# First attention: high and low values beside each other in one weight, two products a tile

### What is the reference?

```python
s = jnp.einsum('bnqkgd,bnskd->bnkgqs', q, kb).astype(jnp.float32) * (HD ** -0.5)
...
p = jnp.exp(logits - m)
probs = p / (jnp.sum(p, axis=-1, keepdims=True) + jnp.exp(sink - m))
o = jnp.einsum('bnkgqs,bnskd->bnqkgd', probs.astype(vb.dtype), vb)
return o.reshape(B_, T, SWA_HEADS * HD) @ w_o
```

### What was edited?

The two value weights are now one for each value head instead of one high and one low: the weight of head `kv` holds its high features beside its low ones, with 64 zeros at the outer side. With one window of 128 columns of it the high probabilities are multiplied by high and low values at once, with another the low probabilities by the high values and the zeros. A tile takes two products of 128x512 instead of three. High by high and high by low of one head now stand in opposite halves of the bank's partitions and have to be added, and since a head fills the whole bank, the two heads take turns: the second head's first tile starts the bank anew and waits until the first head's halves are added, and the next step waits for the second head's. For each head ScalarE copies the half with the low products out into `aSum` (64x512, to the partitions of the other half; `aSum` lies over `aL`), and VectorE adds the other half from the bank. After both, ScalarE makes the high part from `aSum`, behind the next tiles' high parts, and GpSimd makes the low part.

```diff
--- before.py
+++ after.py
@@ -571,6 +571,7 @@
         hm = sb("hm", [KC, SEQ], A_R + 64 * KB)
         aH = sb("aH", [KC, SEQ], A_R + 96 * KB, F32R)
         aL = sb("aL", [KC, SEQ], A_R + 128 * KB, F32R)
+        aSum = sb("aSum", [KC, SEQ], A_R + 128 * KB)
         RX = A_R + 160 * KB
         kH = sb("kH", [SEQ], RX, F32R)
         kL = sb("kL", [SEQ], RX + 4 * KB, F32R)
@@ -626,8 +627,8 @@
             pool.memset(inv_d[:], 1.0 / D).then_inc(consts_set, 1)
             pool.memset(eps[:], EPS).then_inc(consts_set, 1)
             pool.wait_ge(consts_set, 3)
-            pool.memset(vz1H[:, :, 64:P].bitcast(F32), 0.0).then_inc(vz1_zero, 1)
-            pool.memset(vz1L[:, :, 64:P].bitcast(F32), 0.0).then_inc(vz1_zero, 1)
+            pool.memset(vz1H[:, :, 0:64].bitcast(F32), 0.0).then_inc(vz1_zero, 1)
+            pool.memset(vz1L[:, :, P:P + 64].bitcast(F32), 0.0).then_inc(vz1_zero, 1)
 
         QKV_RAW = 9
         QKV_JOBS = [(v, ti) for group, ti in ((0, 0), (0, 1), (3, 1), (3, 0)) for v in range(group, group + 3)]
@@ -873,13 +874,13 @@
 
 
         ATTENTION_STEPS = ("s_done", "s_free", "t_done", "p_hi", "p_lo", "pv_done", "o_hi", "neg_ready", "exp_done",
-                           "den_ready", "rden_ready", "normed0", "normed1", "v_done", "v_hi", "v_lo", "step1")
+                           "den_ready", "rden_ready", "normed0", "normed1", "v_done", "v_hi", "v_lo", "step1", "shifted", "added")
         attention_sems = {v: sem("attention_" + v) for v in ATTENTION_STEPS}
         attention_counts = dict.fromkeys(ATTENTION_STEPS, 0)
 
         def mixed_attention(name, steps, X, pairs, t_tiles, chunks, heads, W, QH, QL, KH, KL, vzH, vzL, in1, sink_of, logits,
                             pT, vsrc, vblocks, bulk, pace, gate=None, chain_max=False, zeroed=None, waits=(), out_lows=None,
-                            q_ready=None, factor=lambda st: 1.0, rings=(2, 2, 4, (2, 3, 4)), vz_free=None):
+                            q_ready=None, factor=lambda st: 1.0, rings=(2, 2, 4, (2, 3, 4)), vz_free=None, sums=None):
 
 
 
@@ -890,11 +891,12 @@
             T_RING = 2
             S_RING, T_BANK, O_BANK, V_BANKS = rings
             (s_done, s_free, t_done, p_hi, p_lo, pv_done, o_hi, neg_ready, exp_done,
-             den_ready, rden_ready, normed0, normed1, v_done, v_hi, v_lo, step1) = (attention_sems[v] for v in ATTENTION_STEPS)
+             den_ready, rden_ready, normed0, normed1, v_done, v_hi, v_lo, step1, shifted, added) = (attention_sems[v]
+                                                                                                   for v in ATTENTION_STEPS)
             before = dict(attention_counts)
             o_lo = out_lows or sem(name + "_o_lo")
             vz_zero = zeroed or sem(name + "_vz_zero")
-            gated, shifted, added = (sem(name + "_" + v) for v in ("gated", "shifted", "added")) if gate else (None,) * 3
+            gated = sem(name + "_gated") if gate else None
             N, nslots = len(steps), len(pT)
             heads_all = 8 if chain_max else 16
             tidx = [0]
@@ -905,7 +907,8 @@
             for what, k in (("s_done", 2 * NP * N), ("s_free", 2 * NP * N), ("t_done", tidx[-1]), ("p_hi", tidx[-1]),
                             ("p_lo", tidx[-1]), ("pv_done", tidx[-1]), ("o_hi", N), ("neg_ready", N), ("exp_done", N),
                             ("den_ready", N), ("rden_ready", N), ("normed0", N), ("normed1", N), ("v_done", values_),
-                            ("v_hi", 2 * values_), ("v_lo", values_), ("step1", N)):
+                            ("v_hi", 2 * values_), ("v_lo", values_), ("step1", N),
+                            ("shifted", N if gate else 2 * N), ("added", N if gate else 2 * N)):
                 attention_counts[what] += k
             bulk_pe, bulk_act, bulk_dve, bulk_sp, bulk_urgent = bulk
 
@@ -917,7 +920,9 @@
                     if k < N and x in at:
                         slot.pair = at.index(x)
                     if k >= 2:
-                        slot.turns = [(k - 2, y) for y in (2 * x, 2 * x + 1) if y < len(t_tiles(steps[k - 2]))]
+                        tiles = len(t_tiles(steps[k - 2]))
+                        per = -(-tiles // X)
+                        slot.turns = [(k - 2, y) for y in range(per * x, min(per * x + per, tiles))]
                     if 1 <= k <= N:
                         per = -(-heads // (X - 1))
                         slot.exps = range(min(per * x, heads), min(per * x + per, heads))
@@ -940,6 +945,18 @@
                 tiles = weighed(i)
                 return tiles[-1][0] if tiles and tiles[-1][1] == len(t_tiles(steps[tiles[-1][0]])) - 1 else None
 
+            def tile_kv(k):
+
+                return [mults[0][0] for vb, off, hss, mults in t_tiles(steps[k])]
+
+            def kv_end(k, kv):
+
+                return len(tile_kv(k)) - tile_kv(k)[::-1].index(kv)
+
+            def halves_ended(i):
+
+                return [(k, kv) for k, x in weighed(i) for kv in range(2) if x + 1 == kv_end(k, kv)]
+
             MX, MX2, NEG, ES, SUM = range(5)
             mx = MX2 if chain_max else MX
 
@@ -953,26 +970,31 @@
 
             def v_high(kv, b, n):
 
-                return (vzH, vzL)[kv][:, b:b + n, 64:P] if gate else vzH[:, b:b + n, P * kv:P * kv + 64]
+                return (vzH, vzL)[kv][:, b:b + n, 64:P]
 
             def v_low(kv, b, n):
 
-                return (vzH, vzL)[kv][:, b:b + n, P * (1 - kv):P * (1 - kv) + 64] if gate else vzL[:, b:b + n, P * kv:P * kv + 64]
+                return (vzH, vzL)[kv][:, b:b + n, P * (1 - kv):P * (1 - kv) + 64]
 
             def o_bank(k):
                 c0, nc_ = chunks(steps[k])
                 return banks[:, O_BANK, (c0 % 4) * P:(c0 % 4 + nc_) * P]
 
-            def o_src(k):
-                return gate["tmp"] if gate else o_bank(k).rearrange("p (c q) -> p c q", q=P)
-
             def o_dst(a, k):
                 c0, nc_ = chunks(steps[k])
                 return a[:, c0:c0 + nc_, steps[k][0] * P:steps[k][0] * P + P]
 
+            def o_sum(k):
+
+                return gate["tmp"] if gate else o_dst(sums, k)
+
+            def o_rows(k, rows):
+
+                return o_bank(k)[rows].rearrange("p (c q) -> p c q", q=P)
+
             def out_low(eng, k):
                 eng.wait_ge(o_hi, before["o_hi"] + k + 1)
-                eng.tensor_tensor(o_dst(QL, k), o_src(k), o_dst(QH, k).bitcast(F32), ALU.subtract).then_inc(o_lo, 1)
+                eng.tensor_tensor(o_dst(QL, k), o_sum(k), o_dst(QH, k).bitcast(F32), ALU.subtract).then_inc(o_lo, 1)
 
             def att_sp(sp):
                 fill = Filler(bulk_sp(sp))
@@ -1044,21 +1066,18 @@
                     g = tidx[k] + x
                     vb, off, hss, mults = t_tiles(steps[k])[x]
                     if x == 0 and gate and k >= 2:
-                        pe.wait_ge(added, k - 1)
-                    if x == 0 and not gate and k >= 1:
-                        pe.wait_ge(o_lo, k)
+                        pe.wait_ge(added, before["added"] + k - 1)
+                    kvs = tile_kv(k)
+                    if not gate and kvs.index(kvs[x]) == x and 2 * k + kvs[x]:
+                        pe.wait_ge(added, before["added"] + 2 * k + kvs[x])
                     pe.wait_ge(p_lo, before["p_lo"] + g + 1)
                     tH, tL = pT[g % nslots]
                     for y, (kv, c0, c1) in enumerate(mults):
-                        f = slice(64 * kv, 64 * kv + P)
-                        if gate:
-                            pe.matmul(o_half(k, kv), (vzH, vzL)[kv][:, vb, 64 * (1 - kv):64 * (1 - kv) + P], tH[:, c0:c1],
-                                      start=x == 0 and y == 0, stop=False)
-                            m = pe.matmul(o_half(k, kv), (vzH, vzL)[kv][:, vb, f], tL[:, c0:c1], start=False,
-                                          stop=x == len(t_tiles(steps[k])) - 1 and y == len(mults) - 1)
-                            continue
-                        _, m = mm3(pe, o_bank(k), vzH[:, vb, f], vzL[:, vb, f], tH[:, c0:c1], tL[:, c0:c1],
-                                   x == 0 and y == 0, x == len(t_tiles(steps[k])) - 1 and y == len(mults) - 1)
+                        first = y == 0 and (x == 0 if gate else kvs.index(kv) == x)
+                        last = y == len(mults) - 1 and x + 1 == (len(kvs) if gate else kv_end(k, kv))
+                        out = o_half(k, kv) if gate else o_bank(k)
+                        pe.matmul(out, (vzH, vzL)[kv][:, vb, 64 * (1 - kv):64 * (1 - kv) + P], tH[:, c0:c1], start=first, stop=False)
+                        m = pe.matmul(out, (vzH, vzL)[kv][:, vb, 64 * kv:64 * kv + P], tL[:, c0:c1], start=False, stop=last)
                     m.then_inc(pv_done, 1)
 
                 for sm, val in waits:
@@ -1144,6 +1163,12 @@
                         m = dve.tensor_scalar(src, src, stat[:, SUM, k % 3, hs:hs + 1], None, ALU.mult)
                     m.then_inc(normed0, 1)
 
+                def add_half(k, kv):
+
```

(36 more changed lines are left out.)

### What does the profiler show before the change?

One profiled execution on the slowest core, in us unless ns is written; L12 is line 12 of the kernel. 1 busy time (PEld: TensorE's weight loads), 2 busy tenths in 40 slices (PEclk: granted clock), 3 DMA queues, 4 the chain that ended last, 5 costly groups with the idle time before them and its releaser, 6 DMA issues.

```text
span 1993.5 us, 26690 instructions
## 1 busy us (share of the span) xinstructions
PE 1942.4 (97%) x9834; PEld 1606.6 (81%) x9834; DVE 1489.0 (75%) x2589; ACT 905.3 (45%) x1731; POOL 323.3 (16%) x278
## 2 busy tenths in 40 slices
PE   8999999999999999999999999999999999999997
PEld 6777787888887788877788888888878777888785
DVE  7778877678888988878889998684366266777734
ACT  6456644655556443333532243662253245555532
POOL 0043433233431000000200001200020012222200
PEclk9999999999999999999999999999999999999998
DMA  4195951465665554444231156233122310111312
GB/s 167 62 240 170 261 132 43 174 200 174 197 205 176 161 169 154 150 154 148 59 132 43 32 149 163 96 121 148 43 110 74 101 35 27 41 28 43 122 43 95
DMA packets 78801, 241.30 MB, mean 121 GB/s; under 512 B 9296, under 2 KB 22096, under 8 KB 74704
## 3 DMA queue, kind: packets, MB, share of 16 engines
q1 hardware_dynamic: 72096, 192.12, 29.3%
q0 software_dynamic: 4272, 38.75, 8.0%
q10 hardware_dynamic: 2304, 8.73, 1.1%
HBM read 195.57 MB, written 68.16 MB: 132 GB/s over the span
## 4 chain that ended last, share of the span: by engine, by line
PE 87%; DVE 7%; ACT 3%; issue 2%; DMA 1%; POOL 0%; SPq 0%; DVEq 0%; ACTq 0%; POOLq 0%
PE banks L177 26%; PE banks L178 26%; PE banks L179 26%; PE banks L1039 3%; PE banks L1022 3%; PE banks L1055 1%; ACT logits L1232 1%; PE banks L1057 1%; DVE wL L172 1%; DVE mod_junk L2228 1%; DVE logits L1108 1%; PE banks L356 1%; DVE xo L3484 0%; DMA raw<-in_wstream 0%; DVE hm L2248 0%
## 5 line engine op out<-in xcount | busy, mean ns | idle before, releaser
L177 PE MATMUL banks<-u2H,wH 128*128 128x512 f32 (+1 forms) x704 | 261.2, 371 | 6.1 <-POOL u2L L439 2.6
L178 PE MATMUL banks<-u2L,wH 128*128 128x512 f32 (+1 forms) x704 | 256.8, 365 | 0.0
L179 PE MATMUL banks<-u2H,wL 128*128 128x512 f32 (+1 forms) x704 | 256.5, 364 | 0.0
L172 DVE TENSOR_TENSOR wL<-raw,wH 128x1024 fp32r<-128x1024 f32 x101 | 125.5, 1243 | 81.2 <-ACT wH L167 81.0
L1263 POOL TENSOR_SCALAR logits<-logits,stat 128x256 f32<-128x256 f32 (+3 forms) x96 | 120.8, 1288 | 305.7 <-DVE stat L1138 305.6
L2641 DVE SCALAR_TENSOR_TENSOR conv_out<-conv_in,par,conv_out 128x1295 f32<-128x1295 f32 x108 | 162.7, 1564 | 0.6
L177 PEld LDWEIGHTS banks<-u2H,wH 128*128 128x128 f32 x704 | 133.6, 190 | 29.4 <-issue 5.7
L179 PEld LDWEIGHTS banks<-u2H,wL 128*128 128x128 f32 x704 | 133.5, 190 | 21.3
L178 PEld LDWEIGHTS banks<-u2L,wH 128*128 128x128 f32 x704 | 133.7, 190 | 20.2 <-issue 0.2
L167 ACT CAST wH<-raw 128x1024 fp32r<-128x1024 f32 x101 | 105.8, 1048 | 80.5 <-DMA raw<-in_wstream 78.4
L177 PE MATMUL banks<-kpH,formH 128*128 128x512 f32 x336 | 132.7, 395 | 5.3 <-DVE hm L2248 3.4
(11 more groups left out here) (435 smaller groups left out, 5141.5 us busy)
## 6 DMA issues: line engine op xcount, KB each, us to landing
raw<-in_wstream SPq DMA_DIRECT2D x101, 512.0 KB, 3.6
mod_w<-in_mod_w SPq DMA_DIRECT2D x48, 512.0 KB, 4.1
hidden_scratch<-hid SPq DMA_DIRECT2D x64, 256.0 KB, 3.5
sraw<-in_sstream SPq DMA_DIRECT2D x28, 512.0 KB, 6.0
sums_scratch<-in_sblocks POOLq DMA_DIRECT2D x12, 1024.0 KB, 11.5
kpR<-hidden_scratch SPq DMA_DIRECT2D x24, 512.0 KB, 5.3
formR<-sums_scratch SPq DMA_DIRECT2D x28, 256.0 KB, 2.7
side_sum<-side_tap POOLq DMA_DIRECT2D x11, 647.5 KB, 5.4
```

Of the source, the lines that this page charges most:

```text
L172: eng.tensor_tensor(wL[:, u % R, :], raw[:, u % R, :], wH[:, u % R, :].bitcast(F32), ALU.subtract)\
L177: first = pe.matmul(out, aH, bH, start=start, stop=False, skip_group_check=more)
L178: pe.matmul(out, aH, bL, start=False, stop=False, skip_group_check=more)
L179: return first, pe.matmul(out, aL, bH, start=False, stop=stop, skip_group_check=more)
```

### How long did it take before?

| what | before |
|---|---|
| median of three runs | 1999.0 us |
| the profiled execution's own time | 1995.34 us |
| its span | 1993.5 us |
| granted TensorE clock, mean | 0.994 |
| TensorE (PE) busy | 1942.4 us, 97% |
| VectorE (DVE) busy | 1489.0 us, 75% |
| ScalarE (ACT) busy | 905.3 us, 45% |
| GpSimd (POOL) busy | 323.3 us, 16% |
| transposes, high and low parts of the first attention's tiles | from 103.8 to about 288 us of the span |
| share of TensorE in the chain that ended last | 87% |

### What was expected?

The prediction took TensorE to set the pace in the attention: 13.6 us of products saved, less 3.5 us of waits and 2 us at the attention's end, about 8 us gained, giving 1991 us, between 1985 and 1998 us.

### Faster or slower?

Slower: a run takes 0.63% more time than it did.

The changed kernel takes 2010.0 us (median of four runs, 2007.89 to 2014.54) against 1998.2 us for the kernel before beside it: ratio 1.0063, 95% interval 1.0046 to 1.0079. It is slower by 12.6 us. The profiled execution spans 2009.0 us; TensorE is busy 1938.1 us of it, VectorE 1511.5, ScalarE 927.5, GpSimd 344.3.

What follows compares the result with a forecast made beforehand.

Steps and rivals of the forecast that it cites:

- The saving of 60 products, 13.6 us: In the attention's 60 tiles, one 128x512 product fewer each on TensorE, 0.227 us apiece: 13.6 us, the most to gain.
- GpSimd's subtractions "also with room": In the attention, GpSimd takes 16 subtractions at about 1.5 us each, 24 us, and has room for them.
- "95% busy" and 3 to 4 us of waits: From 150 to 300 us VectorE holds about 131 us of work, TensorE about 137; TensorE waits 3 to 4 us for low parts.
- the way named for a slower kernel: VectorE sets the pace; some 30 slots end 0.6 us later, 18 us lost against 13.6; about 2003 us; chance of slower 0.08.
- 2 us more at the end of the attention: Output projection waits for copy, addition, high part and GpSimd's subtraction: about 3.3 us of work instead of 1.3, 2 us more.
- Additions at 0.68 us, copies at 0.58 us: In the attention, VectorE gets 32 additions over 64x512 at 0.68 us each, ScalarE 32 copies at about 0.58 us, 18.6 us.

### Why was the prediction wrong?

The forecast was 1991 us, between 1985 and 1998: 8 us gained. The kernel takes 2010.0 us, 12.6 us slower than before by the ratio, so 20.6 us are to be explained.

**The main cause.** In the attention TensorE no longer sets the pace by itself: from 150 to 300 us it is idle for 16.3 us instead of 1.4, mostly until VectorE has made an addition and the tiles' low parts, and VectorE is busy 136.4 us instead of 122.4. VectorE got 32 additions (21.9 us) and was to lose 16 subtractions in return (11.0 us), but GpSimd, which makes them now, holds up VectorE's small sum of the denominators for 7.9 us. With the low part made by a copy on ScalarE instead, which leaves the subtraction out, the kernel takes 1995.5 us, as much as the kernel before (ratio 0.9996, 0.9986 to 1.0006); that is 13 us by the ratios. The additions are the second term: without them 2001.5 us, 8 us. Without both it takes 1985.6 us, 9.8 us faster than before. So the sum is 13 + 8 or 9 lost against about 10 won. The subtraction is no new work, for the kernel before makes it on VectorE; its 13 us say what it costs in the changed kernel, and the additions are what VectorE got anew.

**The saving of 60 products, 13.6 us.** The size was right: tiles start 0.47 us apart instead of 0.68. With neither additions nor subtraction the kernel is 9.8 us faster than before, most of it this saving (the absent subtraction may have a part). In the kernel as changed, putting a third product back costs only 6 us.

**GpSimd's subtractions "also with room", about 1.5 us each and at no cost to VectorE.** This is the step that failed most, with 13 of the 20.6 us. The duration was near (1.29 us), and GpSimd itself had the room. But the subtraction reads two tiles in SBUF, and VectorE's small sum of the denominators, where it falls beside it, is held until GpSimd ends: 9 of 16 times, which makes 652 ns on average instead of 156. With one held division that is about 8.4 us, most of the 11.0 us that VectorE was to be relieved of. Shown from two sides: with the subtraction put back on VectorE the sums take 158 ns and the kernel is no slower (2007.0 us), and a subtraction on an unused tile that nobody waits for costs 7 us by itself. The other 6 us or so of its price are not settled by a run. The traces show a little of it: at two places where the output projection needs a new low part, TensorE stands idle for 2.58 and 2.09 us, and for 1.77 and 1.25 us with ScalarE's copy, with and without the unused subtraction; the unused subtraction was also the shorter one (1.04 us), and part may be clock.

**"95% busy" and 3 to 4 us of waits.** This is the second step that failed, with the other 7 us. The 3 to 4 us were worked out from no row. The kernel with ScalarE's copy has VectorE's load as forecast (131 us forecast for the stretch from 150 to 300 us, 132.8 measured), and still TensorE is idle for 8.8 us there and nothing is gained; with GpSimd's subtraction VectorE is busy 136.4 us and TensorE idle for 16.3. The error is to set two engines' busy times side by side as if they could be packed. In each slot VectorE waits for the scores, TensorE for the low parts, and the low parts stand behind the addition; at 91% busy VectorE leaves TensorE waiting. That the copy and the addition in each slot could outweigh the products was the way named for a slower kernel, with 2003 us; it had the direction, lacked the held instructions, and had too little chance.

**2 us more at the end of the attention, where the output projection waits for the last low part.** About right: TensorE is idle for 2.09 us there (until 307.30 us), where it was not idle before; some microseconds at the lower clock follow.

**Additions at 0.68 us, copies at 0.58 us.** Both sizes right (686 and 581 ns). But 21.9 us of additions cost 8 us, not their full time: without them VectorE waits 17.1 us for ScalarE's high parts instead of 2.3. What ScalarE's copies and the two heads' turns in the bank cost was not tried by itself. The kernel with neither additions nor subtraction keeps both, and 3.8 us of the 13.6 are missing there, or somewhat more if the absent subtraction gave back time too.

**The clock.** The forecast had none of it. In the profile after, the granted clock is well below full in four stretches of the first 320 us (0.77 over 80 to 95 us, 0.89 over 115 to 130, 0.83 over 190 to 200, 0.89 over 305 to 320), where it was 1.00 in all four before. By their lengths that is 3.4 + 1.6 + 1.7 + 1.6 = 8 us of full-speed time. The last three, 5 us, follow waits of 2.19, 2.19 and 2.09 us that the change made, and belong to the price of those waits. The first lies ahead of the changed code, at a pause both kernels have (TensorE busy 1.98 of 5 us), and is put down to chance: the kernel with the subtraction back on VectorE has 1.00 there and takes 2007.0 us all the same.

### What carries over to other kernels?

Moving an elementwise instruction with two SBUF inputs to an idle GpSimd is not free for VectorE: look for what VectorE does at that moment, and whether it too reads two tiles from SBUF. Here tiny instructions held for about a microsecond each cost VectorE 7.9 us, where the work that was moved had cost it 11.0. With TensorE at 99% and VectorE at 82% busy, a change that took 13.6 us off the one and was to add 10.8 us to the other left TensorE waiting, so price the waits of the slot's chain, not the busy shares.

### What did the runs show of the hardware?

- A VectorE addition of 8 numbers a partition, 156 ns alone, is held when it runs beside a GpSimd subtraction of 128x512: nine of nine end 0.02 to 0.04 us after it, 809 to 1916 ns long. The seven with no such subtraction beside them took 156 to 164 ns.
- VectorE's subtractions of 128x512 with one input in PSUM are not held: the 11 beside a GpSimd subtraction take 673 to 681 ns.
- GpSimd's subtraction of 128x512 in SBUF takes 1.29 us (median) and VectorE's 0.68 us.
- VectorE's addition over 64x512 takes 0.69 us, as long as one over 128x512.
- After three of five waits of 2.09 to 2.58 us TensorE's granted clock was at the lower level for some microseconds (after two of them products of 128x512 start 0.43 us apart instead of 0.23); that cost 1.6 to 1.7 us of full-speed time beside each of the three. After the other two the clock stayed full.
